# Tiles of the norm ahead of the second feed-forward layer turned by a transposing DMA in place of TensorE

### What does this kernel compute?

```python
def rmsnorm(x, w):
    xf = x.astype(jnp.float32)
    y = xf * lax.rsqrt(jnp.mean(xf * xf, axis=-1, keepdims=True) + EPS)
    return (y * w.astype(jnp.float32)).astype(x.dtype)

for layer in range(DEPTH):
    hn = rmsnorm(h, norm_mix_w[layer])
    # layer 0: gated convolution and HGRN2; layer 1: retention
    ...
    h = h + mix
    hn = rmsnorm(h, norm_ffn_w[layer])          # layer 1: the norm of the change
    gate, up = jnp.split(hn @ ffn_w_in[layer], 2, axis=-1)
    h = h + (jax.nn.silu(gate) * up) @ ffn_w_out[layer]
return rmsnorm(h, norm_final_w)
```

### Which lines change?

For the norm F1 a step "turn" comes in, two steps after the squares: SyncE waits for the scaled tile and issues one transposing DMA from xn into the tile's columns of hnT. The step "flip" of this norm comes five steps after the squares, where it came three steps after; in it VectorE multiplies the columns of hnT by the weights in place, and TensorE does nothing. GpSimd waits for the DMA of three tiles earlier before it writes into xn again. What read hnT after the release of the flip's bank now waits for the multiply. SyncE walks through the list of steps, so that turns and the transposing DMAs of retention go out in the order of the list. The other norms are as before.

```diff
--- before.py
+++ after.py
@@ -38,6 +38,7 @@
 SEVEN = (0, 1)
 PROD = FP16
 HALF = KD // 2
+TURNED = (F1,)
 SUM_SLOTS = [10, 11, 0, 1]
 
 
@@ -203,10 +204,10 @@
 class Norm:
 
 
-    def __init__(self, p, scale_lag=1, flip_lag=3):
+    def __init__(self, p, scale_lag=1, turn_lag=2):
         self.p = p
         self.n = 0
-        self.scale_lag, self.flip_lag = scale_lag, flip_lag
+        self.scale_lag, self.turn_lag, self.flip_lag = scale_lag, turn_lag, 5 if p in TURNED else 3
 
     def step(self):
         n = self.n
@@ -215,6 +216,8 @@
             yield ("ms", self.p, n)
         if 0 <= n - self.scale_lag < T:
             yield ("scale", self.p, n - self.scale_lag)
+        if self.p in TURNED and 0 <= n - self.turn_lag < T:
+            yield ("turn", self.p, n - self.turn_lag)
         if 0 <= n - self.flip_lag < T:
             yield ("flip", self.p, n - self.flip_lag)
 
@@ -234,7 +237,7 @@
         count["gate_up"] += 1
         if begin:
             return
-        if norm.n < T + 3:
+        if norm.n < T + norm.flip_lag:
             yield from norm.step()
 
     def squares(*tiles):
@@ -668,6 +671,8 @@
     pos_in, rmask_in, rvec_in, fw_in = (sig(n) for n in ("pos_in", "rmask_in", "rvec_in", "fw_in"))
     rnw_in = [sig("rnw_in%d" % i) for i in range(2)]
     yt_in = [sig("yt_in%d" % i) for i in range(3)]
+    turn_in = [sig("turn_in%d" % i) for i in range(NXN)]
+    hn_ok = sig("hn_ok")
     mx_in = [sig("mx_in%d" % i) for i in range(2)]
     out_done = [sig("out_done%d" % i) for i in range(NOT)]
     dve_step, act_step, pool_step = sig("dve_step"), sig("act_step"), sig("pool_step")
@@ -746,6 +751,13 @@
     def xn_ready(p, t):
         return {"dve": (xn_dve, xn_dve.at(t)), "act": (xn_act, xn_act.at(t)), "pool": (xn_ok, xn_ok.at(p, t))}[xn_by(p, t)]
 
+    def turned(p, t):
+
+        return (turn_in[t % NXN], turn_in[t % NXN].at(p, t)) if p in TURNED else bk.filled("flip", p, t)
+
+    def hn_ready(p, t):
+        return (hn_ok, hn_ok.at(p, t)) if p in TURNED else bk.freed("flip", p, t)
+
     def unit(u):
         return u // 8, u % 8 // 2, u % 2
 
@@ -799,7 +811,7 @@
         for s in order:
             if s[0] in ("ffn", "recurrence", "retention"):
                 stage = s[0]
-            elif s[0] == "flip":
+            elif s[0] == "flip" and s[1] not in TURNED:
                 _, p, t = s
                 pt = bk.take(pe, {"even": bank8, "recurrence": bank7, "ffn": bank2, "retention": lambda: 6}[stage](), "flip", p, t)
                 pe.wait_ge(ident_ok, ident_ok.at())
@@ -895,7 +907,7 @@
             elif s[0] == "gate_up":
                 _, l, gi, c, jp, ci, g, _ = s
                 cs = slice(ci * 128, (ci + 1) * 128)
-                pe.wait_ge(*bk.freed("flip", F0 if l == 0 else F1, g * TPG + TPG - 1))
+                pe.wait_ge(*hn_ready(F0 if l == 0 else F1, g * TPG + TPG - 1))
                 for nm in ("ffg", "ffu"):
                     w = weights_of(l, (nm, l, jp))
                     p = bk.take(pe, bank6(), nm, l, gi, c, g)
@@ -1217,7 +1229,13 @@
             bk.release(mx, "conv", "b", u)
 
         for s in order:
-            if s[0] == "flip":
+            if s[0] == "flip" and s[1] in TURNED:
+                _, p, t = s
+                dve.wait_ge(*turned(p, t))
+                tile = hnT[:, :, t * 128:(t + 1) * 128]
+                hn_ok.mark(eng.tensor_tensor(out=hn_of({F0: 0, F1: 1}.get(p, -1))[:, :, t * 128:(t + 1) * 128], in0=tile,
+                                             in1=nw[p].unsqueeze(2).to_broadcast([128, KD, 128]), op=ALU.mult), p, t)
+            elif s[0] == "flip":
                 _, p, t = s
                 dve.wait_ge(*bk.filled("flip", p, t))
                 pt = bk.of("flip", p, t)[:, :].bitcast(BF16).rearrange("p (k c) -> p k c", k=KD)
@@ -1333,7 +1351,7 @@
                 bk.release(up, *use)
             elif s[0] == "ssum":
                 _, l, q, k = s
-                dve.wait_ge(*bk.freed("flip", F0 if l == 0 else F1, 8 * q + 7))
+                dve.wait_ge(*hn_ready(F0 if l == 0 else F1, 8 * q + 7))
                 if l == 1:
                     dve.wait_ge(rot_ok, rot_ok.at(NR - 1, 1, 1))
                 else:
@@ -1543,7 +1561,7 @@
                 pool_step.mark(root(p, t))
                 pool.wait_ge(pool_step, pool_step.n)
                 if t >= NXN:
-                    pool.wait_ge(*bk.filled("flip", p, t - NXN))
+                    pool.wait_ge(*turned(p, t - NXN))
                 elif p > EV:
                     pool.wait_ge(*bk.filled("flip", p - 1, T - NXN + (t - T) % NXN))
                 if p == RT and t < 2:
@@ -1649,7 +1667,14 @@
         rnw_in[0].mark(eng.dma_start(out=rnw[0], in_=dr["ret_norm_w"][:, 0:512].partition_broadcast(128)), by=16)
         sp.wait_ge(*bk.freed("down", 0, 3, T - 1, 1))
         rnw_in[1].mark(eng.dma_start(out=rnw[1], in_=dr["ret_norm_w"][:, 512:1024].partition_broadcast(128)), by=16)
-        for n in range(NT):
+        for s in order:
+            if s[0] == "turn":
+                _, p, t = s
+                sp.wait_ge(*xn_ready(p, t))
+                turn_in[t % NXN].mark(eng.dma_start_transpose(out=hnT[:, :, t * 128:(t + 1) * 128], in_=xn[t % NXN][:]), p, t, by=16)
+            if s[0] != "ret_turn":
+                continue
+            n = s[1]
             sp.wait_ge(ys_ok, ys_ok.at(n))
             if n >= 3:
                 sp.wait_ge(*bk.filled("ret_out", n - 3, 1))
```

### What does the profiler show before the change?

The page is one execution under the profiler, slowest core; times in us unless marked ns, Lnnn a source line. Parts: engine busy times, 40 slices in busy tenths (PEclk is TensorE's granted clock), DMA queues, the critical chain, the costliest instruction groups (busy, mean ns, idle before and its releaser), DMA issues.

```text
span 1726.2 us, 28347 instructions; the slowest of 8 cores (1724.8 to 1726.2 us)
## 1 busy us (share of the span) xinstructions
PE 1674.4 (97%) x8476; PEld 786.8 (46%) x8476; DVE 1093.6 (63%) x1949; ACT 578.5 (34%) x1037; POOL 631.8 (37%) x812
## 2 busy tenths in 40 slices
PE   4898999999999999999999999999999999999998
PEld 2444455544444444444444444444454444444443
DVE  4655667576656656677666666666766755555558
ACT  4356776322403304322222222222342132130333
POOL 3313666500000000367677677677882000000002
PEclk9999999999999999999999999999999999999999
DMA  8722022231314311333224225224216222221004
GB/s 237 118 40 40 14 34 42 45 70 25 55 25 68 61 20 31 62 64 50 41 40 74 41 35 79 41 32 77 34 26 98 38 42 43 37 50 25 13 1 196
DMA packets 67282, 93.49 MB, mean 54 GB/s; under 512 B 46400, under 2 KB 46656, under 8 KB 67136
## 3 DMA queue, kind: packets, MB, share of 16 engines
q0 software_dynamic: 16704, 60.82, 21.9%
q1 hardware_dynamic: 50144, 30.76, 7.4%
q10 hardware_dynamic: 288, 0.10, 0.0%
HBM read 133.60 MB, written 8.39 MB: 82 GB/s over the span
## 4 chain that ended last, share of the span: by engine, by line
PE 90%; DVE 4%; issue 2%; DMA 1%; ACT 1%; POOL 1%; DVEq 0%; POOLq 0%; ACTq 0%; SPq 0%
PE pm L779 57%; PE pm L789 27%; PE pm L1009 1%; PE pm L1004 1%; PE pm L784 1%; DMA h<-x 1%; DVE h L1193 1%; PE pm L1000 1%; ACT junk L1047 0%; DVE arena L1503 0%; PE pm L991 0%; DMA wring<-wtiles 0%; DVE pm L1395 0%; DVE hnT L1225 0%; DVE arena L1263 0%
## 5 line engine op out<-in xcount | busy, mean ns | idle before, releaser
L779 PE MATMUL pm<-wring,arena 128*128 128x512 bf16 x2176 | 497.6, 379 | 0.2 <-issue 0.2
L1193 DVE TENSOR_TENSOR h<-pm,h 128x512 f32<-128x512 f32 x416 | 285.1, 689 | 196.9 <-PE pm L779 195.8
L779 PE MATMUL pm<-hnT,wring 128*128 128x512 bf16 (+1 forms) x1408 | 324.7, 384 | 11.3 <-DVE hnT L1225 8.4
L779 PEld LDWEIGHTS pm<-wring,arena 128*128 128x128 bf16 x2176 | 211.9, 98 | 252.1 <-issue 1.2
L779 PE MATMUL pm<-wring,hnT 128*128 128x512 bf16 x1280 | 300.6, 380 | 0.0
L1519 POOL DMA_DIRECT2D wring<-wtiles x116 | 64.7, 566 | 643.0 <-PE pm L789 357.5
L789 PE MATMUL pm<-hnT,wring 128*128 128x512 f16 x960 | 235.9, 379 | 3.6 <-DVE pm L1395 1.3
L779 PEld LDWEIGHTS pm<-hnT,wring 128*128 128x128 bf16 (+1 forms) x1408 | 137.7, 99 | 175.3 <-issue 20.1
L779 PEld LDWEIGHTS pm<-wring,hnT 128*128 128x128 bf16 x1280 | 122.3, 98 | 133.4 <-issue 1.0
L1395 DVE TENSOR_TENSOR pm<-pm,arena 128x512 f32<-128x512 f32 x80 | 56.0, 700 | 151.4 <-PE pm L789 151.4
L789 PEld LDWEIGHTS pm<-hnT,wring 128*128 128x128 f16 x960 | 93.1, 98 | 119.3 <-issue 10.1
(11 more groups left out here) (133 smaller groups left out, 1971.4 us busy)
## 6 DMA issues: line engine op xcount, KB each, us to landing
wring<-wtiles POOLq DMA_DIRECT2D x116, 512.0 KB, 8.0
h<-x SPq DMA_DIRECT2D x16, 512.0 KB, 9.1
out<-arena SPq DMA_DIRECT2D x16, 512.0 KB, 2.6
arena<-arena SPq DMA_TRANSPOSE x80, 2.4
xn<-positions SPq DMA_DIRECT2D x4, 256.0 KB, 4.9
arena<-ret_norm_w SPq DMA_DIRECT2D x4, 256.0 KB, 8.5
wring<-norm_final_w SPq DMA_DIRECT2D x1, 512.0 KB, 4.1
smask<-c_smask SPq DMA_DIRECT2D x1, 256.0 KB, 12.3
```

The costliest lines, as they stand in the source:

```text
L779: mm = eng.matmul(out, lhsT=lhs[i], rhs=rhs[i], start=i == 0, stop=i == n - 1)
L1193: bk.release(eng.tensor_tensor(out=hs, in0=bk.of(*use)[:, :], in1=hs, op=ALU.add), *use)
```

### What were the times without the change?

| | |
|---|---|
| three timed runs, us | 1729.45, 1763.45, 1915.69 (median 1763.45) |
| profiled execution, us | 1727.73 |
| its span on the slowest core, us | 1726.2 (all cores 1724.8 to 1726.2) |
| granted TensorE clock, all cores | 0.994 to 0.996 |
| TensorE busy | 1674.4 us, 97% |
| VectorE busy | 1093.6 us, 63% |
| GpSimd busy | 631.8 us, 37% |
| ScalarE busy | 578.5 us, 34% |
| chain that ended last | TensorE 90%, VectorE 4%, DMA 1% |

### What did the forecast say?

The prediction took TensorE to bound the kernel late in retention and at the start of the second feed-forward layer. Its terms, -7.0 + 2.1 + 6 = +1 us on a profiled 1727.7 us, led to 1730 us, range 1722 to 1766 us.

### Faster or slower?

The kernel now needs 1.6% more time.

The changed kernel took 1753.67 us (median of six runs, lowest 1753.07). The ratio to the kernel before is 1.0156, 95% interval [1.0098, 1.0215]: slower without doubt, while this interval leaves open on which side of 2% it lies. The profiled execution took 1753.75 us, with a span of 1752.0 us on the slowest core; before it was 1727.73 us and 1726.2 us.

A forecast was written before the change was run, and what follows sets the result against it.

The forecast's parts named there:

- 7.0 us less on TensorE: Late retention and feed-forward start: eight transposes of each of 16 tiles leave TensorE, 0.44 us per tile, 7.0 us saved.
- 8 us of new waits: Start of the second feed-forward layer: TensorE waits about 2.1 us for tile 11 and about 6 us for tile 15.
- A transposing DMA lands in 3 to 5 us everywhere: Turned tiles: one DMA of twice the width estimated at 3 to 5 us, hidden by three retention steps of about 7 us.
- the sum: Whole kernel: -7.0 us of transposes, +2.1 us for tile 11, +6 us for tile 15, giving +1 us.
- the way to the other side: Transposing DMAs beside weight loads take far longer than 5 us, stalling TensorE 2 to 3 us per tile; near 1770 us.
- TensorE alone bounds retention, GpSimd has room: Late retention: TensorE is busy for 71.20 of 72.00 us and bounds the kernel; VectorE, ScalarE and GpSimd have room.
- The multiply keeps its price when its operand moves to SBUF: VectorE's multiply of the turned tiles, now from SBUF in place, still takes 1.22 us.
- VectorE's order makes TensorE wait for tiles 11 and 15: Feed-forward start, lag of five: multiplies stand behind other VectorE work; TensorE waits about 2.1 us and about 6 us.

### Why was the prediction wrong?

The prediction had 1730 us, within 2% of before: 7.0 us less on TensorE against 8 us of new waits. The change cost 24 us, 1753.67 us. The range of 1722 to 1766 us held the time, but only as room for the scatter of the times before: no change was forecast, and the kernel became clearly slower. The steps in turn:

**A transposing DMA lands in 3 to 5 us everywhere: this step failed, and it is the largest loss that the sum did not have.** The median landing was indeed 3.1 us. But GpSimd issues six weight loads of 512 KB just where tiles 12 to 15 are turned, and beside them the DMA of tile 12 took 24.1 us and that of tile 13 20.9 us. VectorE multiplies the tiles in the order of its list, so it waited 8.84 us for tile 12, and TensorE waited 15.52 us for tile 15. The norm buffers did not decide it: with three of them the scaling of tile 15 waited 13.23 us for the DMA of tile 12, but tile 15 was turned by 1333.8 us (issue at 1330.7 us, 3.0 us to landing), and VectorE came to it only at 1335.20 us. With the six loads held back until the last tile had landed, no DMA took more than 3.3 us, TensorE's wait shrank to 5.74 us, and the stretch from the end of retention to the seven-product scheme took 35.2 us in place of 45.1 us (27.7 us before the change). So 9.9 of the 17.4 us lost there are the late landing. With tiles 12 to 15 turned by TensorE again the stretch took 28.8 us. The sum took a median landing time from a kernel where loads and transposes seldom meet. Its trace already had a hint of the price: of the 64 transposing DMAs of retention in the kernel before, half the size of the new ones, the slowest took 10.3 us, beside weight loads.

```profile
L1656 SPq DMA_TRANSPOSE arena<-arena x64: 1189/1191/1892, 783.8 to 1292.3; - x64
...
DMA to landing us min/median/max: 2.3/2.3/10.3
```

The prediction did name the collision with the loads as the way to the other side, at 2 to 3 us for each tile and some 1770 us in all; it was two tiles, and 9.9 us. How the two kinds of DMA met is in the DMA view of the changed kernel for 1309 to 1325 us, while both queues had work (queue: packets, MB, share of the 16 engines):

```profile
q0 software_dynamic: 709, 2.58, 96.3%
q1 hardware_dynamic: 708, 0.18, 9.9%
```

The loads (q0) and the transposes (q1) moved as many packets, but a packet of a load was about 3.6 KB and one of a transpose about 0.25 KB, so the transposes got some 7% of the bytes. The Trainium skill, DMA: Bandwidth & Descriptors, section "Queues, rings and completion order", says that each DMA engine takes turns between the queues it has work for, one packet at a time. The traces agree: 709 packets of the one queue and 708 of the other in these 16 us.

**TensorE alone bounds retention, GpSimd has room: this failed.** The steps late in retention last 6.99 us before the change, and in one such step GpSimd goes from one operation to the next, with no idle time but its own handovers:

```profile
1262.96 1.27 POOL L1615 TENSOR_TENSOR arena<-arena 128x512 bf16<-128x512 f32 x1
1264.19 1.27 POOL L1620 TENSOR_TENSOR arena<-arena 128x512 f32<-128x512 f32 x1
1265.55 0.19 POOL L1526 TENSOR_SCALAR nst<-nst 128x1 f32<-128x1 f32 x1
1265.89 0.55 POOL L1528 TENSOR_TENSOR nst<-nst 128x1 f32<-128x1 f32 x1
1266.68 1.12 POOL L1551 TENSOR_SCALAR xn<-h,nst 128x1024 bf16<-128x1024 f32 x1 [0.24 <-POOL nst L1528]
1267.76 0.55 POOL L1603 TENSOR_TENSOR arena<-arena,nst 128x1 f32<-128x1 f32 x1
1268.48 0.26 POOL L1605 TENSOR_SCALAR arena<-arena 128x1 f32<-128x1 f32 x1 [0.18 <-POOL arena L1603]
1268.83 1.04 POOL L1608 TENSOR_SCALAR arena<-arena 128x1024 bf16<-128x1024 f32 x1
1269.95 1.27 POOL L1615 TENSOR_TENSOR arena<-arena 128x512 bf16<-128x512 f32 x1
```

The steps last 6.99 us as well when TensorE no longer transposes and the multiply reads its first operand from PSUM (which gives the layer other data, but the same instructions), although TensorE then waits: in 50 us of that kernel, 3.6 us for ScalarE, which had waited for GpSimd.

```profile
PE pm L1012 <- ACT arena L1190: 3.6, 6, 1.7
```

GpSimd's list with its handovers is thus as long as a step, though its busy time before was only 62.81 of 72 us. Transposes taken off TensorE brought 508.5 - 507.5 = 1.0 us in retention, where the sum of 0.44 us for each of eleven tiles has 4.8 us. The chain of waits of the kernel with the operand in PSUM shows it, one GpSimd operation behind the other:

```profile
1262.57 1.27 POOL arena L1638
...
1264.27 0.56 POOL nst L1546
...
1265.05 1.12 POOL xn L1569
...
1266.17 0.52 POOL arena L1621
...
1266.86 0.27 POOL arena L1623
...
1267.21 0.89 POOL arena L1626
```

**The multiply keeps its price when its operand moves to SBUF: this failed.** It costs VectorE 1.2 to 2.0 us in place of 1.22 us, and what counts more, it shuts GpSimd out: operations of 1.27 us took 2.12 to 2.25 us beside it, and one of 0.19 us took 1.26 us. As GpSimd set the pace, each such delay lengthened a step, the last five to between 7.83 and 8.89 us, and retention took 7.0 us more. With the operand from PSUM retention took 507.5 us in place of 515.5 us and the whole kernel 1744.00 us: this edit alone gave back 9.7 us, 8.0 us of them in retention. The transposing DMAs were all still there, so they did not stretch the steps. The Trainium skill, SBUF — State Buffer, section "SBUF: two separate sides", says that VectorE and GpSimd share a pair of ports as an exclusive lock, which a VectorE operation with two SBUF inputs takes against a GpSimd operation that reads SBUF. The traces agree: with two inputs in SBUF the GpSimd operation got most of its time only after the multiply had ended, with one of them in PSUM the two overlapped at full speed.

**VectorE's order makes TensorE wait for tiles 11 and 15: this was right.** Forecast were about 2.1 and 6 us. Measured were 2.25 us for tile 11 in the changed kernel, and, once the loads were out of the way, 5.74 us for tile 15. Not in the sum was what a wait does to TensorE's clock. After the wait of 15.52 us the granted clock was 0.50, 1.2 GHz in place of 2.4, for the next 3.6 us, and 32 matmuls took 9.21 us in place of 7.07 us; after the wait of 5.74 us they took 9.02 us. That is 2 us more for each long wait. The waits, 2.25 and 15.52 us, and the 2.1 us of the clock, less five transposes at 0.44 us, make 17.7 us; the stretch lost 17.4 us. That it comes out so near is partly chance: the stretch also has a wait of 1.61 us for the last transposing DMA of retention itself, and against it TensorE was about 2 us further in its work when that DMA, the mark, was issued.

**Main cause.** The change slowed the kernel because it moved the work onto two things that were already needed at that time: the DMA engines beside six weight loads (9.9 us), and the SBUF access that VectorE and GpSimd share, with GpSimd already setting the pace (8.0 us), on top of the waits from the longer lag. The removal of both at once gave 1736.02 us. The 7.6 us that are left above the kernel before (1728.41 us) are the place of the multiplies in VectorE's order with the longer lag: waits of 2.25 and 5.73 us and the lower clock behind them (32 matmuls in 8.75 us and 32 in 8.52 us, each in place of 7.07), 11.1 us, less the transposes saved, five at 0.44 us and 1.0 us in retention, which makes 7.9 us. That this part goes with a shorter lag was not tried.

### What carries over to other kernels?

Before work is taken off a busy engine, compare the length of a step with the chains of the other engines, handovers included: an engine busy for 87% of the time can set the pace, and then the relief is worth nothing and each delay of that engine costs in full. Look at what else uses the DMA engines in the very stretch where a new DMA must land, at the longest landing time and not at the median, and at the size of the packets on both sides; then follow the late landing along the engine that meets it first, since everything behind it in that engine's list is late too. When an operand moves from PSUM to SBUF, look at what GpSimd does at the same time.

### What did the runs show of the hardware?

- A transposing DMA from SBUF to SBUF of a 128x1024 bf16 tile landed in 3.0 to 3.3 us when the six loads of 512 KB came behind it (up to 5.1 us in the kernel with both edits, for which the cause was not looked for), and in 20.9 and 24.1 us beside them. The 128x512 ones landed in 2.3 us in the median and in up to 10.3 us before the change and 12.1 us after it.
- While loads and transposes were both under way, from 1309 to 1325 us of the changed kernel, the two queues moved 709 and 708 packets, with 2.58 and 0.18 MB in them.
- A GpSimd operation of 1.27 us took 2.12 to 2.25 us beside a VectorE multiply with both operands in SBUF, and the multiply 1.5 to 2.0 us in place of 1.22 us; with one operand in PSUM both kept their times.
- After a wait of 5.74 us TensorE came back at a granted clock of 0.50 (1.2 GHz) for some 3.7 us, as after one of 15.52 us; after one of 2.25 us the next 32 matmuls took 7.07 us at 1.00 in the two kernels with both operands in SBUF and 8.75 us in the two with the PSUM operand, although late in retention the waits before it had been the shorter ones there (0.27 to 1.7 us against 1.2 to 4.3 us); what decides is open. The rows, in the kernel with the six loads later, around its wait of 5.74 us (columns: stretch, length, busy time of TensorE, its weight loads, VectorE, ScalarE and GpSimd, clock, DMA share, GB/s):

```profile
1320.20:1325.80 5.60, 0.00 (x0) 0.00 (x0) 5.44 (x7) 0.00 (x0) 0.00 (x0) 0.75 1.05 152
1325.80:1329.50 3.70, 3.60 (x9) 1.35 (x10) 0.00 (x0) 0.00 (x0) 0.00 (x0) 0.50 1.06 163
1329.50:1334.70 5.20, 5.20 (x24) 2.31 (x23) 1.45 (x3) 1.19 (x2) 0.53 (x1) 0.96 1.02 162
```
